# Norm statistics carried into the next tile's steps, and a gated projection issued ahead of its scale

## What was changed

The norm of the projection (`r1`) is cut in two. Eleven steps make `xb`, the squares and their sums; the two statistics steps (`stat(0)`, then `stat(1)` with `fin`) are carried over and ride on steps 2 and 5 of the next tile's list, or are pushed behind idle steps after the last tile. `A` now waits for `xb` only, issues `ahead` groups into banks that it holds, and evicts them once the scale is issued. The number of queue steps per group is given by `sched`: it was five per group in the second sequence's first two tiles and four in the third, and is two there now. In the first sequence the first tile issues four groups ahead, and the second tile's transposes come in a burst of ten steps after the sixth group. `load_conv` and the loads around it move by one call.

```diff
+    carry = deque()
+    def push_tail(slack):
+        while carry:
+            for _ in range(slack):
+                push(lambda: None)
+            push(*carry.popleft())
+    def push_all(steps):
+        late = list(carry)
+        carry.clear()
+        at = dict(zip((2, 5), late))
+        for n, (fn, tag) in enumerate(steps):
+            if n in at:
+                cf, ct = at.pop(n)
+                def both(cf=cf, fn=fn, ct=ct):
+                    cf()
+                    done.add(ct)
+                    fn()
+                push(both, tag)
+            else:
+                push(fn, tag)
...
     def need(tag):
         while tag not in done:
+            if not bg:
+                assert carry
+                push_tail(0)
             pop(bg)
...
-        for i in range(15):
-            push(lambda i=i: step(i), ...)
+        def body(i):
+            if i < 8:
+                mkxb(i)
+                sq(i)
+            if i == 7:
+                quad(0)
+            if i == 10:
+                quad(1)
+            if i >= 3 and i % 2 == 1 and i <= 9:
+                add((i - 3) // 2)
+        def close():
+            stat(1)
+            fin()
+        carry_new = [(lambda: stat(0), ("st", s, l, j)), (close, (kind, s, l, j))]
+        return [(lambda i=i: body(i), {7: ("xb", s, l, j), 10: ("sq", s, l, j)}.get(i)) for i in range(11)], carry_new
+
+    def norm_in(s, l, j, xbv, head=()):
+        steps, late = norm_closures(s, l, j, r1, "r1", True, xbv)
+        push_all(list(head) + steps)
+        carry.extend(late)
+        if j + 1 == NJ:
+            push_tail(2)
...
-    def A(s, l, j, n=1):
-        need(("r1", s, l, j))
+    def A(s, l, j, sched=(2,) * 8, ahead=2, then=None):
+        need(("xb", s, l, j))
...
+        for g in range(8):
+            q, h = g // 2, g % 2
             bk, bb = next_bank()
+            mm(bk[:, 0:DA], [... w_a[:, k, (1 - h) * DA:(2 - h) * DA] ...])
+            pend.append((q, h, bk, bb))
+            if g + 1 >= ahead or ("r1", s, l, j) in done:
+                need(("r1", s, l, j))
+                for p in pend:
+                    gate(*p)                  # sigmoid, or a * sigmoid, with the scale r1
+                pend = []
+                if then is not None:
+                    then()
+                    then = None
+            tick(sched[g] - 1)
+            tick(1 if sched[g] else 0)
...
                     pre(0, 0)
-                    need(("r1", 0, 0, 0))
-                    band_pool()
-                    pre(0, 1)
-                    A(s, l, 0, 2)
+                    need(("sq", 0, 0, 0))
+                    push_tail(0)
+                    A(s, l, 0, (0, 0, 0, 0, 0, 10, 6, 5), 4, lambda: (band_pool(), pre(0, 1)))
                     band_vec()
                     pre(0, 2)
-                    A(s, l, 1, 2)
-                    need(("r1", 0, 0, 2))
                     pre(0, 3)
+                    A(s, l, 1, (0,) + (3,) * 7, 3)
                 else:
                     pre(s, 2)
-                    A(s, l, 0, 4)
-                    need(("r1", s, 0, 1))
                     load_conv(0)
+                    A(s, l, 0)
                     pre(s, 3)
-                    A(s, l, 1, 4)
-                    need(("r1", s, 0, 2))
+                    A(s, l, 1)
...
-                A(s, l, 2, 3)
+                A(s, l, 2, (3,) * 8 if s == 0 else (2,) * 8)
...
-            need(("r1", s, l, 3))
+            need(("sq", s, l, 3))
```

More of the change, by code:

```diff
@@ L421, in tick @@
             pop(lo)
+    carry = deque()
[18 more added lines that the diff above has]
+                push(fn, tag)
+        for n in sorted(at):
+            push(*at[n])
     def need(tag):
         while tag not in done:
+            if not bg:
+                assert carry
+                push_tail(0)
             pop(bg)
@@ L679, in step @@
                 fin()
-        for i in range(15):
-            push(lambda i=i: step(i), (kind, s, l, j) if i == 14 else None, nq if kind == "r2" else None)
+        if kind == "r2":
+            for i in range(15):
+                push(lambda i=i: step(i), (kind, s, l, j) if i == 14 else None, nq)
+            return []
+        def body(i):
[19 more added lines that the diff above has]
+            push_tail(2)
     def x_tr(s, j):
@@ L710, in x_tr @@
         if s == 0 and j == 0:
[L711 to L714, removed]
+            return [(first, None)]
+        return [(lambda k=k: f(k), None) for k in range(8)]
     def last_down(s, ci):
@@ L769, in pre @@
     def pre(s, j):
-        x_tr(s, j)
+        head = x_tr(s, j)
         if s > 0 and j < 2:
-            push(lambda: x_dma(s, j + 2))
+            head.append((lambda: x_dma(s, j + 2), None))
         if s == 0 and j == 1:
-            push(lambda: x_dma(0, 3))
+            head.append((lambda: x_dma(0, 3), None))
         if j == 3:
-            push(lambda: None, ("x3", s))
-        norm_closures(s, 0, j, r1, "r1", True, s == 0 or j >= 2)
+            head.append((lambda: None, ("x3", s)))
+        norm_in(s, 0, j, s == 0 or j >= 2, head)
     def y2b(u, i):
@@ L793, in xct, with gate @@
         return xcv[:, t // 8, t % 8, :]
-    def A(s, l, j, n=1):
-        need(("r1", s, l, j))
+    def A(s, l, j, sched=(2,) * 8, ahead=2, then=None):
+        need(("xb", s, l, j))
         yt = ytok[(j + 1) % 2]
-        for q in range(4):
-            tc_ = slice(q * 128, (q + 1) * 128)
+        br = B("r", "r1", j)
+        rd = [bxb(j, k) for k in range(8)]
+        pend = []
+        def gate(q, h, bk, bb):
             rc = r1[:, 4 * j + q:4 * j + q + 1]
-            br = B("r", "r1", j)
-            rd = [bxb(j, k) for k in range(8)]
-            bk, bb = next_bank()
[L804 to L816, removed]
+            sg = sig[q % 2]
+            if h == 0:
+                act_op(sg[:], bk[:, 0:DA], AF.Sigmoid, [bb, br], [sg.b()], scale=rc)
+            else:
+                stt(yt[:, q, :], bk[:, 0:DA], rc, sg[:], ALU.mult, ALU.mult, [bb, br, sg.b()],
+                    [yt.b(q, lo=768 * q, n=768)])
+        for g in range(8):
+            q, h = g // 2, g % 2
+            bk, bb = next_bank()
+            mm(bk[:, 0:DA], [(xb[j][:, k, q * 128:(q + 1) * 128], w_a[:, k, (1 - h) * DA:(2 - h) * DA])
+                             for k in range(8)], rd + [w_a.b(1 - h, grp="w_a")], [bb])
+            pend.append((q, h, bk, bb))
[3 more added lines that the diff above has]
+                    gate(*p)
+                pend = []
+                if then is not None:
[3 more added lines that the diff above has]
+            tick(1 if sched[g] else 0)
         ydt = yd[s % 2]
@@ L1154, in FFN @@
                     if n == 7:
-                        norm_closures(s, l + 1, j, r1, "r1", True)
+                        norm_in(s, l + 1, j, False)
                     tick(1)
```

## The computation

```python
for l in range(2):
    h = rms_norm(x, norm1_g[l])          # x * rsqrt(mean(x*x) + eps) * g
    z = h @ w_in[l]                      # 1024 -> 1792 columns, for three mixers
    ya = conformer_conv(z[..., :768])    # a * sigmoid(gate), conv 31, LayerNorm, silu, @ w_pw
    yb = spatial_gating(z[..., 768:1536])
    yc = multiscale_pool(z[..., 1536:])
    x = x + concat(ya, yb, yc) @ w_out[l]
    h = rms_norm(x, norm2_g[l])
    gate, up = split(h @ w_gate_up[l])   # 2 x 2816 columns
    x = x + (silu(gate) * up) @ w_down[l]
return rms_norm(x, final_g)              # x: 16 x 2048 x 1024, float32
```

## The kernel as it stood

| what | value |
|---|---|
| median of 3 executions | 2805.18 us (lowest 2803.93) |
| profiled execution: its time / its span | 2805.93 / 2804.1 us |
| TensorE busy | 2715.0 us (97% of the span) |
| VectorE / ScalarE / GpSimd busy | 1198.0 / 753.6 / 182.6 us |
| share of TensorE in the chain that ended last | 90% |
| mean granted TensorE clock of the cores | 0.989 to 0.994 |
| spans of the eight cores | 2796.2 to 2804.1 us |

### Its profile

The page is one execution under the profiler, slowest core; times in us unless marked ns, Lnnn a source line. Parts: engine busy times, 40 slices in busy tenths (PEclk is TensorE's granted clock), DMA queues, the critical chain, the costliest instruction groups (busy, mean ns, idle before and its releaser), DMA issues.

```text
span 2804.1 us, 41382 instructions; the slowest of 8 cores (2796.2 to 2804.1 us)
## 1 busy us (share of the span) xinstructions
PE 2715.0 (97%) x14284; PEld 1395.3 (50%) x14492; DVE 1198.0 (43%) x2217; ACT 753.6 (27%) x1316; POOL 182.6 (7%) x298
## 2 busy tenths in 40 slices
PE   6999999999999999999979999999999999999998
PEld 4664444444565444444556644444445654444445
DVE  5646232333664632314355572332336644314234
ACT  4552101101654201010345521011026532010103
POOL 3110100000010010000010101000000100000001
PEclk8999999999999999999989999999999999999999
DMA  9311542210223082121433206312003031222103
GB/s 201 64 44 29 86 71 34 38 16 17 47 42 72 1 122 49 31 42 23 151 111 64 36 18 102 59 31 39 15 16 59 25 53 17 52 53 38 38 16 120
DMA packets 124026, 150.29 MB, mean 54 GB/s; under 512 B 71728, under 2 KB 98224, under 8 KB 121776
## 3 DMA queue, kind: packets, MB, share of 16 engines
q0 software_dynamic: 36512, 97.33, 21.0%
q1 hardware_dynamic: 87312, 50.31, 6.7%
HBM read 215.05 MB, written 25.69 MB: 86 GB/s over the span
## 4 chain that ended last, share of the span: by engine, by line
PE 90%; DVE 4%; issue 3%; ACT 2%; DMA 1%; POOL 1%; DVEq 0%; ACTq 0%; POOLq 0%; SPq 0%
PE quad L344 81%; PE quad L1050 3%; PE quad L362 2%; PE quad L880 2%; PE quad L746 1%; DVE h2T L395 1%; DVE sqr L383 1%; DMA xst<-x 1%; ACT sqa L373 1%; PE quad L743 1%; PE quad L874 1%; DVE xb L389 0%; DVE xT L383 0%; POOL rF L761 0%; DVE osF L395 0%
## 5 line engine op out<-in xcount | busy, mean ns | idle before, releaser
L344 PE MATMUL quad<-h2T,ring 128*128 128x512 bf16 x5520 | 1214.4, 379 | 9.8 <-DVE h2T L395 3.9
L344 PEld LDWEIGHTS quad<-h2T,ring 128*128 128x128 bf16 x5632 | 550.1, 98 | 664.1 <-issue 4.1
L383 DVE TENSOR_TENSOR act<-tsil,quad 128x512 bf16<-128x512 f32 x352 | 242.1, 688 | 930.6 <-PE quad L344 912.8
L373 ACT ACTIVATE tsil<-quad 128x512 f32<-128x512 f32 x352 | 210.1, 597 | 1506.1 <-PE quad L344 1488.5
L344 PE MATMUL quad<-act,wd 128*128 128x512 bf16 x2506 | 552.4, 379 | 2.8
L383 DVE TENSOR_TENSOR xT<-xT,quad 128x512 f32<-128x512 f32 x576 | 394.2, 687 | 324.8 <-PE quad L344 317.7
L344 PEld LDWEIGHTS quad<-act,wd 128*128 128x128 bf16 x2560 | 250.2, 98 | 301.1
L373 ACT ACTIVATE sqa<-xT 128x512 bf16<-128x512 f32 x256 | 149.1, 623 | 186.3 <-DVE sqr L383 162.6
L344 PE MATMUL quad<-w_a_sb,xb 128*128 128x384 bf16 x1024 | 184.9, 342 | 0.0
L344 PE MATMUL quad<-w_uv_sb,xb 128*128 128x384 bf16 x1024 | 170.3, 326 | 0.0
L344 PEld LDWEIGHTS quad<-w_a_sb,xb 128*128 128x128 bf16 x1024 | 102.2, 101 | 69.7 <-issue 12.2
(11 more groups left out here) (124 smaller groups left out, 1767.9 us busy)
## 6 DMA issues: line engine op xcount, KB each, us to landing
ring<-w_gate_up POOLq DMA_DIRECT2D x88, 512.0 KB, 7.3
wd<-w_down POOLq DMA_DIRECT2D x12, 1536.0 KB, 12.6
xst<-x SPq DMA_DIRECT2D x24, 512.0 KB, 8.0
out<-osA SPq DMA_DIRECT2D x16, 512.0 KB, 5.1
out<-osF SPq DMA_DIRECT2D x16, 512.0 KB, 2.7
w_a_sb<-w_a POOLq DMA_DIRECT2D x8, 768.0 KB, 22.2
w_uv_sb<-w_uv POOLq DMA_DIRECT2D x8, 768.0 KB, 34.5
yd<-ytok SPq DMA_DIRECT2D x16, 384.0 KB, 2.9
```

Of the source, the lines that this page charges most:

```text
L344: ins = e.matmul(out, l, r, start=(first and i == 0), stop=(last and i == n - 1))
L373: return e.activation(out=out, in_=in_, func=func, **kw)
L383: return P.add(eng, lambda e, out=out, in0=in0, in1=in1, op=op: e.tensor_tensor(out=out, in0=in0, in1=in1, op=op), reads=reads, writes=writes)
```

## On the chip

Faster: a run takes 0.92% less time than it did.

The changed kernel takes 0.9908 of the time before, with a 95% interval of 0.988 to 0.9937: a small gain, under 2%. It took 2777.43 and 2780.44 us, against 2803.93 to 2805.18 us. Some executions run with a lower granted clock on the cores of one die or both; these are left out here, and of a profiled execution of that kind only the cores or stretches at the full clock are read. The profiled execution of the changed kernel took 2777.43 us, and its slowest core spans 2775.6 us. Over the eight cores the median span went from 2799.8 to 2771.4 us.

The account below looks back on a forecast made before the run. The prediction took TensorE to bound the kernel everywhere, leaving 89 us of idle time and low-clock stretches to reach. It summed 2805 - 16 (waits) - 3 (clock) + 2 (first tile's groups) = 2788 us, between 2771 and 2803.

Parts of the forecast that it names:

- two groups issued ahead of the scale cover the chain: At the norm's column sums: two projection groups ahead cover some 3 us of a chain whose longest wait is 6.0 us.
- The load of `x`, which the change was not to shorten: First load of x: TensorE's 11.3 us wait there was said not to be shortened by the change.
- The 16 us of waits: At the norm's column sums: a little under half of TensorE's 36.1 us of waits, 16 us, would go.
- such a move, to the bf16 tile: Near the start, with VectorE busy 16.79 of 20 us, the wait mostly moves from the statistics to the tile itself.
- The 3 us of clock: At the changes of sequence and layer: fuller work should bring back some 3 us of clock.
- The 2 us that the first tile's groups were to cost at the start: At the start: the first tile's five groups, standing ahead of the second tile's transposes, cost 2 us.

## Afterwards

### Why the prediction was right in its time and wrong in its reason

The kernel was forecast at 2788 us, between 2771 and 2803; it took 2777 to 2780 us, by a ratio of 0.9908 (0.988 to 0.9937). The forecast class, within 2%, was right, and the gain was half as large again as the 17 us of the sum. TensorE bounds the kernel, and the change could only reach its idle time and its stretches at a low clock: that held. What failed was the reason, and a term that the sum left out.

**The main cause.** The time was won by the order in which TensorE gets its work, at four places: 10.4 us at the start, 5.9 and 4.8 us at the two layer changes, 6.0 us at the sequence change. The layer changes, 10.7 us together, are explained by one thing. TensorE works in the order of issue. Before, each tile's column sums stood three queue steps (one and a half projection groups, at two steps each) behind the sums of squares that they read; VectorE and ScalarE were further behind than that, so TensorE stopped at four tiny matmuls while ready projection groups stood behind them. The change puts six steps between the two. The waits at the column sums of the first layer change went from 4.1 to 0.2 us, and over the whole kernel from 36.1 to 2.0 us. With the whole change but the carry of the statistics the layer changes lost nearly all their gain again (643.2 and 666.0 us, against 637.6 and 662.5 with it and 643.5 and 667.3 before). With the carry and the projection, step counts and start as before, they had it in full (637.6 and 662.5 us). Four idle steps that make the list as long as before, and the distance longer, left them at 637.3 and 661.8 us: it is the distance and not the shorter list.

That ScalarE is as full there as before is seen in windows of the first layer change, one of the kernel before and two of the changed kernel (length; busy TensorE, weight load, VectorE, ScalarE, GpSimd; clock; DMA share; GB/s):

```profile
740.00:750.00 10.00, 6.21 (x40) 3.24 (x38) 5.94 (x16) 10.00 (x16) 0.61 (x1) 0.90 0.17 46
...
720.00:730.00 10.00, 9.81 (x72) 5.83 (x70) 6.91 (x18) 10.00 (x20) 1.08 (x2) 1.00 0.12 37
730.00:740.00 10.00, 10.00 (x66) 6.06 (x65) 6.52 (x17) 10.00 (x16) 1.76 (x3) 1.00 0.45 79
```

ScalarE is busy without a gap in all three. Before, that left TensorE 6.21 us of work in 10; in the changed kernel TensorE works 9.81 and 10.00 us. The Trainium skill, "Trainium Architecture — The Big Picture", Inside one NeuronCore, says that each engine has its own instruction stream and that they synchronize only through semaphores; the traces agree: the late sum stopped TensorE only when the matmul that needed it was next (for 3.11 us in a layer change of the changed kernel without the carry).

**The failed step: that two groups issued ahead of the scale cover the chain.** The sum took the early issue of the projection for the mechanism. At three of the four places there is none: the changed program issues every scale before the projection that it scales begins, as the old one did, and only the first sequence's first three tiles have groups ahead (four, three and one). With the projection waiting for its scale again, and all else as changed, the slowest core spanned 2771.9 us, against 2775.6 us, and the start took 112.4 us, against 114.5: the early issue brought nothing. The prediction had the right wait in the right row, but did not ask what stood at the head of TensorE's queue. At the layer changes it was the column sum of a later tile, in the middle of another tile's projection. That the time still fell into the range is owed to the bound on what could be gained and to luck: the range was 32 us wide, and the gain came in good part from places and terms that the sum did not have.

**The load of `x`, which the change was not to shorten.** This was the second wrong step, a term put at nothing. TensorE's waits for it fell from 11.3 to 6.7 us (medians over eight cores 11.7 and 6.8). Before, the second tile's transposes stood behind one projection group and waited 4.56 us for their input; now six groups stand before them and they do not wait. From the timelines of TensorE, two lines of the kernel before and two of the changed kernel:

```profile
21.86 2.72 PE L344 MATMUL quad<-w_a_sb,xb 128*128 128x384 bf16 x8
29.14 2.79 PE L362 MATMUL quad<-identF,xst 128*128 128x128 f32 x12 [4.56 <-DMA xst<-x]
...
27.74 2.76 PE L344 MATMUL quad<-w_a_sb,xb 128*128 128x384 bf16 x16
30.33 3.66 PE L362 MATMUL quad<-identF,xst 128*128 128x128 f32 x32
```

On every core of the three kernels with the old order at the start this wait is 9.8 to 12.9 us in all, on every core of the five with the new order 5.3 to 8.1 us, with the carry and without it, with the early issue and without it.

**The 16 us of waits.** The sum counted 16 us of the 36.1 us at the column sums as gone. Idle time fell by 19.4 us (22.7 us by the medians over eight cores). Of the 36.1 us, 34.1 left the column sums, and part came back elsewhere: 6.0 us at the first tile's first group, and 6.6 us more at the evictions of the sequence change. The prediction expected such a move, to the bf16 tile; that wait is 3.3 us. Against these stand the 4.6 us of the load.

**The 3 us of clock.** The sum had 3 us come back from fuller work at the changes of sequence and layer. The size was about right, the place only in part. The projection's 1024 matmuls took 3.6 us less by the medians over eight cores; the 9.0 us between the two slowest cores (184.9 to 175.9) come in part from which core was slowest: the one before was, with one other, the worst at the sequence change (48.8 us for its 256 projection matmuls there, against 43.0 to 44.7 us on six cores). By place the medians fell by 2.2 us at the start, 1.9 and 1.1 us at the layer changes, and rose by 1.7 us at the sequence change (43.9 to 45.6), whose mean granted clock went from 0.947 to 0.936 by the medians. So there the clock gave nothing, though on the slowest core two stretches of 20 us went from 0.83 to 0.98 and 1.00. What the lower of the engine's two levels, 1.2 and 2.4 GHz, costs is seen there in the kernel before: eight matmuls behind a 3.04 us stop took 2.72 us, against 1.46 us.

**The 2 us that the first tile's groups were to cost at the start.** The sign was wrong. Five kernels with the new order at the start took 112.4 to 114.9 us there, with or without the carry, and three with the old order 120.3 to 124.9 us. The second tile's transposes do begin later (30.33 us, against 29.14), but they run as one burst, done at 34.0 us where the old order spread them over projection groups to 38.1 us, and the second tile's projection begins at 39.9 us instead of 45.6. The groups (six, where the sum had five) fill the wait for the load, 4.9 of the 10.4 us by the medians. Of the new order's other parts the early issue is excluded; the dropped wait for a scale gave, together with the carry, a start of 120.3 us; what the burst and the new step counts give by themselves was not tried.

**The sequence change.** It gained 6.0 us, and only by two parts together: the new step counts alone gave 0.9 us, and the change without them 0.9. With the new counts and without the carry it took 107.1 us, 4.7 us less than before, so the carry is at most a small part of it; which part of the rest goes with the counts stays open. With the new counts alone the waits at the column sums fell, on one core, from 12.8 to 8.0 us, but one at the evictions of the transposes rose from 2.8 to 7.3 us. With the old counts and all the rest, the slowest core waited 12.8 us at the evictions there (7.5 behind the sigmoid, 5.3 behind VectorE's output scaling) and 2.6 us at a column sum. That both wait on the same overloaded VectorE and ScalarE is read from the traces and was not tried by itself.

### What to carry to other kernels

Where a small matmul reads what a slower engine is still making, look at what stands behind it in TensorE's order: moving that one matmul a few groups later was worth the whole wait here. Count the distance in groups between a producer's issue and its use, and make it longer than the producer's lag under its worst load. Before a gain is put down to work issued early, look in the order of issue whether any is: here none was at three of four places. Put work that is ready in front of work that waits for a load. Price a wait with the clock behind it, over all cores and not on the slowest alone: at the first layer change the 5.9 us were 4.0 us of idle time and 1.9 us of slower matmuls.

### What was not expected of the hardware

A distance that is a little too short saves almost nothing: 4 or 5 steps left 3.8 of 4.1 us, and 6 steps left 0.2. The first convolution's input, stored and loaded back, arrived at different times on the cores of one execution, between 95.8 and 99.5 us. One core waited 2.6 us for it, three 0.2 to 1.4 us, and four not at all; on the four that waited, the convolution began 1.2 us after the last load had landed. On the first, the mean granted clock fell to 0.74 over the next 20 us, and it left the start at 119.3 us, where the median was 114.5; this core set the kernel's time. Two cores of the kernel before waited 1.9 and 2.0 us there and stayed at 1.00.
